# 32 KB weight rows, attention units among the last projection chunk, and a shared last norm in a two-layer mixer and expert kernel

### What does this kernel compute?

```python
for layer in range(DEPTH):
    x = _layernorm(DN_ALPHA * x + mixers[layer](x), *norms1[layer])
    x = _layernorm(DN_ALPHA * x + _hier_moe(x, *moes[layer]), *norms2[layer])

def _nsa_mixer(...):          # layer 1; layer 0 is a gated convolution and a linear recurrence
    z = x @ w_in              # q, three pairs of k and v, gate logits
    ...                       # rope; compressed k and v by a two-layer MLP
    o = gb[..., 0:1] * o_c + gb[..., 1:2] * o_s + gb[..., 2:3] * o_w
    return o @ w_out

def expert_block(args):
    xb, eb = args
    h = jax.nn.silu(xb @ w_gate[eb]) * (xb @ w_up[eb])
    return h @ w_down[eb]
```

### What was edited?

It has three parts.

1. Gate and up of an expert lie interleaved in HBM, so that one load of 4 MB fills two neighbouring slots with rows of 32 KB. Down stays as it is. The last two experts' gate and up come in two loads that hold four of the eight k of both.
2. In the mixer of layer 1 the last projection chunk (4, for the second half of the queries) is cut into pieces of two or four k, and the first scores, the compression and the first three transposes run between them. The other engines' order follows: the rotation of those queries, their transposes and the compressed scores come later. kT and the probability tiles P move from the work area into the ring slot of unit 2, so that slot is refilled only after the last attention product, and the order of the expert loads in layer 1 follows.
3. The last norm is written anew: statistics of both halves first, then VectorE and ScalarE each take part of the centring and scaling, and GpSimd multiplies and adds the parameters for two of the four tiles. The square root's table is loaded ahead of the second norm of each layer.

```diff
+        nmr = par[:, 0:NT]
...
-        kT = w_(0, 1024).rearrange("p (a b t) -> p a b t", a=2, b=2)
+        spare = ring[:, (MIX_BASE[1] + 2) % RING, :]
+        kT = spare[:, 0:1024].rearrange("p (a b t) -> p a b t", a=2, b=2)
...
-        P = w_(10752, 1536).rearrange("p (n s) -> p n s", n=3)
+        P = spare[:, 1024:2560].rearrange("p (n s) -> p n s", n=3)
...
-        SC = [0, 1, 2, 6]
+        SC = [2, 6, 1, 0]
         OB = [5, 7, 5, 7]
-        VALUES_AT = {9: (0,), 10: (1,), 11: (2,), 12: (3,), 13: (4,), 14: (5,), 15: (6,), 16: (7,), 18: (8,), 20: (9,), 22: (10,)}
-        EVAC_AT = {11: 0, 13: 1, 17: 2}
+        VALUES_AT = {10: (0,), 11: (1,), 12: (2,), 13: (3,), 14: (4,), 15: (5,), 16: (6,), 17: (7,), 18: (8,), 20: (9,), 22: (10,)}
...
+                d = a[f"l{L}_expert_w_down"]
+                gu = a[f"l{L}_gate_up"]
                 if type(e) is int:
-                    return [w[e].rearrange("(p k) c -> p k c", p=128) for w in (g, u, d)]
-                return [w[bass.ds(e, 1)].rearrange("o (p k) c -> p (o k) c", p=128) for w in (g, u, d)]
+                    return [gu[e], d[e].rearrange("(p k) c -> p k c", p=128)]
+                return [gu[bass.ds(e, 1)].rearrange("o p n c -> p (o n) c"), d[bass.ds(e, 1)].rearrange("o (p k) c -> p (o k) c", p=128)]
 
...
+                def load_in(n, src):
+
+                    s = slot_of(n)
+                    sp.dma_start(ring[:, s:s + 2, :], src).then_inc(full[s], 16)
+
+                for e, k in ([(0, 0), (0, 1), (1, 0)] if L == 0 else [(0, 0), (1, 0), (0, 1)]) + [(1, 1), (2, 0), (2, 1)]:
+                    for src in (expert_srcs(L, e)[k],):
+                        n = EXP_BASE[L] + 3 * e + 2 * k
                         m = n - RING - MIX_BASE[L]
-                        if m >= 0:
+                        if m >= 0 or (k == 0 and m == -1):
+                            m += 1 - k
                             if L == 0:
                                 sp.wait_ge(*((S["z0_done"], 2 * m + 2) if m < 5 else (S["resid_ps"], m - 2)))
                             else:
-                                sp.wait_ge(*((S["z1_done"], 2 * m + 2) if m < 5 else
+                                sp.wait_ge(*((S["z1_done"], 2 * m + 2) if m in (0, 1, 3, 4) else
                                              (S["pv_done"], 4) if m < 7 else (S["resid_ps"], 8 + m - 4)))
-                        load(n, src)
-
-                def expert_loads(e, r, parts=(0, 1, 2)):
+                        (load, load_in)[k == 0](n, src)
...
+                        (load, load_in)[k == 0](EXP_BASE[L] + 3 * r + 2 * k, src)
...
+                    s, src = slot_of(EXP_BASE[L] + 3 * r), expert_srcs(L, e)[0]
+                    sp.dma_start(ring[:, s:s + 2, 0:2048], src[:, :, 0:2048]).then_inc(S[f"half_{e}"], 16)
+                    sp.dma_start(ring[:, s:s + 2, 2048:4096], src[:, :, 2048:4096]).then_inc(full[s], 16)
...
+            g, b = gb_view(1, 1)
+            pool.wait_ge(S["gb2_loaded"], 64)
+            for t in range(NT):
+                pool.wait_ge(S["fin_z"], (1, 3)[t])
+                h = 1 - t
+                xs, cs = x_tok[:, t, 512 * h:512 * h + 512], slice(512 * h, 512 * h + 512)
+                pool.tensor_tensor(xs, xs, g[:, cs], ALU.mult).then_inc(S["fin_scaled"], 1)
+                pool.wait_ge(S["fin_scaled"], t + 1)
+                pool.tensor_tensor(xs, xs, b[:, cs], ALU.add).then_inc(S["x_ready"], 1)
 
...
+                def project_in(c, t, ks=range(KT)):
 
                     w = unit(MIX_BASE[1] + c)
-                    if c >= 2:
+                    b = 7 if (c, t) == (4, 1) else 2 * (c % 2) + t
+                    if c >= 2 and b != 7 and ks[0] == 0:
                         pe.wait_ge(S["z1_evac"], 2 * (c - 2) + t + 1)
-                    for k in range(KT):
-                        last = mm(bank[2 * (c % 2) + t][:, :], xT1[:, k, 128 * t:128 * t + 128], w[:, k, :],
+                    for k in ks:
+                        last = mm(bank[b][:, :], xT1[:, k, 128 * t:128 * t + 128], w[:, k, :],
                                   start=(k == 0), stop=(k == KT - 1))
-                    last.then_inc(S["z1_done"], 1)
+                    if ks[-1] == KT - 1:
+                        last.then_inc(S["z1_done"], 1)
 
                 def turn_c(n):
 
...
-                project_in(4, 0)
-                project_in(4, 1)
...
+                project_in(4, 0, range(0, 2))
...
                 def scores(p):
 
                     if p == 0:
-                        pe.wait_ge(S["z1_evac"], 10)
                         pe.wait_ge(S["kT_ready"], 2)
                         pe.wait_ge(S["qT_evac"], 1)
+                    if p == 1:
+                        pe.wait_ge(S["z1_evac"], 9)
...
                     if n >= 2:
                         pe.wait_ge(S["pt_evac"], n - 1)
                     if n < 2:
-                        pe.wait_ge(S["qT_evac"], 4)
+                        pe.wait_ge(*((S["qT_evac"], 2), (S["gl_evac"], 4))[n])
...
+                scores(0)
+                project_in(4, 0, range(2, 4))
+                compress()
+                project_in(4, 0, range(4, KT))
+                project_in(4, 1, range(0, 2))
+                scores(1)
+                turn(0)
+                project_in(4, 1, range(2, 4))
+                turn(1)
+                project_in(4, 1, range(4, 6))
+                turn(2)
+                project_in(4, 1, range(6, KT))
+                pe.wait_ge(S["z1_rope"], 9)
+                pe.wait_ge(S["vbd_ready"], 2)
+                pe.wait_ge(S["kc_evac"], 2)
+                turn_q(0, 1, 5)
+                scores(2)
+
+                for n in range(3, UNITS):
                     if n % 2 and n // 2 + 2 < UNITS // 2:
                         scores(n // 2 + 2)
+                    if n == 4:
+                        pe.wait_ge(S["z1_rope"], 10)
+                        pe.wait_ge(S["qT_evac"], 3)
+                        turn_q(1, 1, 5)
                     turn(n)
-                    if n == 1:
+                    if n == 4:
+                        scores_c(0)
                         scores_c(1)
-                    if n == 8:
+                    if n == 9:
                         pe.wait_ge(S["pc_ready"], 1)
...
+                if q % 2:
+                    fn(exp_warm[:, :], eps, ACT.Sqrt).then_inc(S["act_step"], 1)
...
+                    if q == 3:
+                        act.wait_ge(S["fin_scale"], t + 1)
+                        for h in ((1,), (1, 0))[t]:
+                            fn(x_tok[:, t, 512 * h:512 * h + 512], bank[2 * t + h][:, :], ACT.Identity, scale=rstd[:, t:t + 1],
+                               bias=nmr[:, t:t + 1]).then_inc(S["fin_z"], 1)
...
-                chunk(4, 0)
-                chunk(4, 1)
...
-                evac_q(1, 1, 3)
                 exps(1)
+                chunk(4, 0)
                 exps(2)
                 for n in range(UNITS):
                     evac(n)
                     if n + 3 < UNITS:
                         exps(n + 3)
-                    if n == 1:
+                    if n == 0:
+                        chunk(4, 1)
+                        evac_q(0, 1, 5)
+                    if n == 2:
+                        evac_q(1, 1, 5)
+                    if n == 4:
...
+            def last_norm():
+
+                g, b = gb_view(1, 1)
+                for t in range(NT):
+                    for h in range(2):
+                        dve.wait_ge(S["resid_ps"], 12 + 2 * t + h + 1)
+                        step(v.bn_stats(stats[:, t, h, :], bank[2 * t + h][:, :]))
+                    settle()
+                    v.bn_aggr(mv[:, t, :], stats[:, t, :, :].rearrange("p h s -> p (h s)")).then_inc(S["var_ready"], 1)
+                    dve.wait_ge(S["var_ready"], 6 + t + 1)
+                    dve.wait_ge(S["sd_ready"], 6 + t + 1)
+                    step(v.reciprocal(rstd[:, t:t + 1], sd[:, t:t + 1]))
+                    settle()
+                    v.scalar_tensor_tensor(nmr[:, t:t + 1], mv[:, t, 0:1], -1.0, rstd[:, t:t + 1], ALU.mult, ALU.mult).then_inc(S["fin_scale"], 1)
+                dve.wait_ge(S["gb2_loaded"], 64)
+                xs = x_tok[:, 0, 0:512]
+                step(v.scalar_tensor_tensor(xs, bank[0][:, :], mv[:, 0, 0:1], g[:, 0:512], ALU.subtract, ALU.mult))
+                settle()
+                v.scalar_tensor_tensor(xs, xs, rstd[:, 0:1], b[:, 0:512], ALU.mult, ALU.add).then_inc(S["x_half"], 1)
+                dve.wait_ge(S["fin_z"], 2)
+                xs = x_tok[:, 1, 512:1024]
+                step(v.tensor_tensor(xs, xs, g[:, 512:1024], ALU.mult))
+                settle()
+                v.tensor_tensor(xs, xs, b[:, 512:1024], ALU.add).then_inc(S["x_half"], 1)
+
...
+                maxes(0)
+                maxes(1)
+                own_rows()
                 scales(0)
-                for n in range(UNITS):
+                scales(1)
+                rotate_q(1, 0)
+                maxes(2)
```

(101 more changed lines are left out.)

9 lines of the change are left out of this document (removed).

### What does the profiler show before the change?

One profiled execution on the slowest core, in us unless ns is written; L12 is line 12 of the kernel. 1 busy time (PEld: TensorE's weight loads), 2 busy tenths in 40 slices (PEclk: granted clock), 3 DMA queues, 4 the chain that ended last, 5 costly groups with the idle time before them and its releaser, 6 DMA issues.

```text
span 1246.6 us, 14766 instructions
## 1 busy us (share of the span) xinstructions
PE 1188.0 (95%) x5612; PEld 524.2 (42%) x5612; DVE 275.9 (22%) x816; ACT 207.0 (17%) x482; POOL 83.6 (7%) x125
## 2 busy tenths in 40 slices
PE   9999999999997999999999899999999999999895
PEld 7876533333332333334446557533333333333331
DVE  3424311111111111113234736211111111111113
ACT  1401111011101111011124732210111011011111
POOL 0000100000000000000100430100000000000000
PEclk9999999999998999999999899999999999999998
DMA  9984599999999999999993036799999999999994
GB/s 353 408 328 169 217 422 411 429 428 427 427 428 427 428 428 427 428 423 405 327 301 138 1 117 227 286 396 428 429 429 428 428 428 427 427 428 428 428 422 182
DMA packets 52525, 452.54 MB, mean 363 GB/s; under 512 B 4368, under 2 KB 8528, under 8 KB 26880
## 3 DMA queue, kind: packets, MB, share of 16 engines
q1 hardware_dynamic: 49056, 440.55, 86.0%
q0 software_dynamic: 2704, 9.23, 2.2%
q10 hardware_dynamic: 720, 2.12, 0.4%
HBM read 448.74 MB, written 3.15 MB: 362 GB/s over the span
## 4 chain that ended last, share of the span: by engine, by line
PE 76%; DMA 13%; ACT 4%; DVE 3%; issue 2%; SPq 1%; POOL 0%; DVEq 0%; POOLq 0%; ACTq 0%
PE bank L782 29%; PE bank L793 14%; PE bank L802 8%; DMA ring<-in_l_expert_w_up 6%; PE bank L541 6%; DMA ring<-in_l_expert_w_down 5%; PE bank L486 4%; PE bank L513 4%; ACT work L1134 2%; PE bank L504 1%; PE bank L870 1%; SPq L332 1%; DMA work<-x_rows,ints 1%; PE bank L669 1%; PE bank L652 1%
## 5 line engine op out<-in xcount | busy, mean ns | idle before, releaser
L782 PE MATMUL bank<-ring,work 128*64 128x512 f32 x1024 | 456.0, 598 | 16.6 <-DMA ring<-in_l_expert_w_up 9.0
L783 PE MATMUL bank<-ring,work 128*64 128x512 f32 x1024 | 456.2, 598 | 0.0
L782 PEld LDWEIGHTS bank<-ring,work 128*64 128x64 f32 x1024 | 135.6, 137 | 321.3 <-issue 315.0
L793 PE MATMUL bank<-ring,work 128*64 128x512 f32 x512 | 232.2, 596 | 6.8 <-DVE work L1595 4.4
L794 PE MATMUL bank<-ring,work 128*64 128x512 f32 x512 | 232.3, 597 | 0.0
L1595 DVE TENSOR_TENSOR work<-work,bank 128x256 f32<-128x256 f32 x64 | 27.0, 421 | 619.7 <-ACT work L1126 619.7
L802 PE MATMUL bank<-work 64*128 64x512 f32 x512 | 127.2, 615 | 9.9 <-DVE work L1623 2.1
L783 PEld LDWEIGHTS bank<-ring,work 128*64 128x64 f32 x1024 | 135.5, 137 | 0.0
L793 PEld LDWEIGHTS bank<-ring,work 128*64 128x64 f32 x512 | 69.8, 138 | 152.0 <-issue 146.8
L1130 ACT ACTIVATE work<-bank 128x512 f32<-128x512 f32 x62 | 37.0, 597 | 582.0 <-PE bank L783 582.0
L435 POOL COPY work<-work 128x512 f32 x62 | 38.1, 615 | 797.5 <-PE bank L783 753.1
(11 more groups left out here) (240 smaller groups left out, 747.5 us busy)
## 6 DMA issues: line engine op xcount, KB each, us to landing
ring<-in_l_expert_w_down SPq DMA_DIRECT2D x64, 2048.0 KB, 27.5
ring<-in_l_expert_w_gate SPq DMA_DIRECT2D x60, 2048.0 KB, 20.6
ring<-in_l_expert_w_up SPq DMA_DIRECT2D x60, 2048.0 KB, 24.6
ring<-in_l_w_in SPq DMA_DIRECT2D x9, 2048.0 KB, 20.8
ring<-in_l_expert_w_gate SPq DMA_DIRECT2D x8, 1024.0 KB, 30.6
ring<-in_l_expert_w_up SPq DMA_DIRECT2D x8, 1024.0 KB, 31.7
ring<-in_l_w_out SPq DMA_DIRECT2D x2, 2048.0 KB, 20.9
ring<-in_l_w_out SPq DMA_DIRECT2D x8, 512.0 KB, 15.8
```

The costliest lines, as they stand in the source:

```text
L782: mm(bank[4][0:64, :], window[:, k, :], wg[:, k, :], start=(k == 0), stop=(k == KT - 1))
L783: last = mm(bank[4][64:128, :], window[:, k, :], wu[:, k, :], start=(k == 0), stop=(k == KT - 1))
L793: mm(bank[6][0:64, :], hin[:, k, :], wd[:, k, 0:512], start=(k == 0), stop=(k == 3))
```

### How long did it take before?

| | |
|---|---|
| median of three runs | 1247.55 us (1247.37 to 1248.99) |
| profiled execution, its time and its span | 1248.63 us, 1246.6 us |
| TensorE busy (matmul) | 1188.0 us, 95% |
| VectorE, ScalarE, GpSimd busy | 275.9, 207.0, 83.6 us |
| read from HBM | 448.74 MB |
| chain of waits, by engine | PE 76%, DMA 13%, ACT 4%, DVE 3% |
| an expert's period on TensorE where no load is waited for (964.65 to 977.79 us) | 13.1 us |
| chunk 4 of the input projection in layer 1 | 654.9 to 668.7 us |
| first expert of layer 1 begins; its slots are freed | 783.2 us; 791.5 us |
| last attention product (the ring slots are freed) | 740.7 us |
| GpSimd product of two 128x512 tiles (line 412) | 1.04 us |

### What was expected?

It took both expert stages to be bound by the weight stream, with time taken off attention moving the end equally. Sum: 1247.5 - 2 (rows) - 5 (attention) - 1.5 (last norm) = 1239 us, range 1233 to 1244.

### Did it help?

About level: a run takes 0.35% more time than it did.

The changed kernel took 1251.26 us (median of 16 runs, 1249.10 to 1259.56), the kernel before 1248.53 us (16 runs, 1245.55 to 1253.27): ratio 1.0035, 95% interval 1.0019 to 1.0051. It is slower by about 0.35%, where 1239 us was forecast. A ratio here compares all runs of both kernels, so it need not be the quotient of their medians (1.0022): between the medians the loss is 2.7 us, by the ratio it is 4.4 us.

A forecast was written before the change was run, and what follows sets the result against it.

The forecast's parts named there:

- 32 KB rows: Expert weight loads: doubling the row gains 0.4%, perhaps 3 us over some 780 us of saturated stream; 2 us counted.
- attention: Second layer's mixer: units start earlier, the last projection chunk fills TensorE's gaps; 5 us counted of 8.
- the last norm: Kernel's end: a table load of 1.28 us and VectorE's last two pairs of passes leave the path; 1.5 us gained.
- The prediction's own way to the slower side: Attention: waits behind VectorE's rotations cost TensorE 4 us more than it fills, larger rows gain nothing: about 1250 us; slower 0.03.

### Why was the prediction wrong?

It forecast 1239 us as the sum of three gains: 2 us by 32 KB rows, 5 us in attention, 1.5 us in the last norm. The kernel got slower: 2.7 us between the medians, 4.4 us by the ratio of 1.0035. In the two profiled executions the terms were -4.8, +6.7 and +0.5 us, together +2.4. The main cause is the new attention order, which lost 6.7 us where 5 were to be gained.

**Attention: the step that failed, and the main cause of the result.** The step was "the change starts the units earlier and fills the gaps with the 14 us of the last projection chunk; VectorE and ScalarE keep all their work, so I count 5 of the 8". With the attention order alone, on the kernel before, the time rose by a ratio of 1.0040 (1.0022 to 1.0058; 5.0 us); with it alone put back, the changed kernel had a ratio to before of 0.9976 (0.9955 to 0.9998; 3.0 us faster). The stretch from the last projection chunk or the compression to the last attention product, with the same 596 matmuls, went from 85.7 to 92.4 us. Two things were missed.

First, the gaps aren't where the chunk was put. Three transposes fit among its pieces, and all of its 14 us are spent by 678.35 us. What came behind was as serial as before: the last queries' evacuation, their rotation, their transposes, the tile of unit 4. TensorE waited 0.74 us for transposed queries, 2.94 us for the rotation and 1.02 us for the tile. The waits moved; they weren't filled.

Second, the chunk had done other work where it stood. Before, it ran ahead of the compression's 7 us, and VectorE rotated the last queries at 662.7 and 669.5 us, after idle times of 5.0 and 4.5 us, hidden under TensorE's own work. TensorE's and VectorE's timelines of the kernel before (start us, us, engine, line, operation [idle before <- what ended it]):

```profile
654.85 13.90 PE L541 MATMUL bank<-ring,work 128*128 128x512 f32 x32
668.68 7.13 PE L601 MATMUL bank<-ring,work 128*64 128x256 f32 x64
```

```profile
662.65 0.43 DVE L1321 TENSOR_TENSOR work<-work 128x256 f32<-128x256 f32 x1 [5.03 <-ACT work L994]
...
669.52 0.43 DVE L1321 TENSOR_TENSOR work<-work 128x256 f32<-128x256 f32 x1 [4.51 <-ACT work L994]
```

And of VectorE in the changed kernel:

```profile
682.65 0.42 DVE L1386 TENSOR_TENSOR work<-work 128x256 f32<-128x256 f32 x1
```

With the chunk dealt out, the queries arrive later, and the last rotation (682.65 to 685.0 us) falls among the row maxima, with TensorE waiting. "Keeps all its work" was true; that the work lost its cover wasn't seen.

These waits cost twice. TensorE, busy for 4.3 of the 9 us from 678 us, was granted 1.2 GHz from 686.2 us on for 17.1 us (6.8 us before), and the compressed scores took 6.9 instead of 3.8 us. Of the 6.7 us, 4.6 are busy time at the lower clock and 2.1 are idle. With 12 and 4 idle matmuls in the two waits, and nothing else changed, the stretch took 89.2 us and the kernel had a ratio to before of 1.0002 (0.9983 to 1.0022). The other 3.4 us of that stretch are, by its rows, 2.2 us in which TensorE did no work of the kernel (7.4 for 5.2 us, the 3.9 us of idle matmuls counted in) and 1.3 us by which that work took longer (81.8 for 80.5 us). The clock still fell there, at 692.4 us for 10.2 us, though TensorE had been busy for 7.9 of the 9 us from 680 us and was running the compressed scores; why it fell then isn't shown. Moving the rotation ahead of the maxima moved the wait to the next tile (3.27 us) and gave 2.1 us back (stretch 90.3 us), and dealing the compressed scores out in two halves made it worse (94.1 us), so no single bad place in the order was found whose mending gives all the time back.

The page *TensorE: Matmul & The Clock Gate* of the Trainium skill, under "What's actually happening", says that the array's clock is gated by how busy the engine has been recently. The traces agree for the fall behind the waits, which filler of the fitted size put off from 686.2 to 692.4 us; the fall at 692.4 us came behind a nearly full TensorE, so there the timeline's busy time doesn't show the reason.

The prediction's own way to the slower side (new waits in order behind VectorE's rotations, 4 us) named the right place, and it should have had far more weight: no row showed that the chunk would fill the gaps at the right time. That its total of about 1250 us lies near the result is luck. It had the larger rows at nothing and the norm at a gain of 1.5 us, and it left out the clock, which took 4.6 us where the new waits took 2.1.

**32 KB rows: the mechanism right, the size within what the executions scatter.** Packets of 16 KB took a median of 614 ns, packets of 32 KB 1215 ns, so a doubled row saves 13 ns, about three times the fixed cost of 4.5 ns estimated from the 2 KB rows; and windows of 360 us in the two expert stages rose from 428 to 430 GB/s. Both stages stayed bound by the stream. From the loads that follow the first expert to the last scatter, layer 0 took 2.5 us less (1.45 us ahead became 3.91 us ahead) and layer 1 2.3 us less (2.5 us behind became 0.17 us behind): together 4.8 us, not 2. But this is one pair of executions. The same two spans took 884.3 and 884.9 us in the two kernels profiled with 16 KB rows, and 879.5 to 884.3 us in the six with 32 KB rows: 0 to 4.8 us less than before, 2.7 us on average. The kernel with the larger rows and the new norm, and the old attention, was 3.0 us faster by its ratio (0.2 to 5.6). So the rows gain some 3 us, with wide play, and hid part of the attention's loss.

**The last norm: wrong sign.** The step was that GpSimd's products of 1.04 us each would end the work 1.5 us earlier. The table load of 1.28 us did leave the path. But the sharing was priced with GpSimd's time from another stage. The end of the last norm in the changed kernel, in its timeline (start us, us, engine, line, operation):

```profile
1239.62 1.26 POOL L477 TENSOR_TENSOR x_tok<-x_tok,work 128x512 f32<-128x512 f32 x1
1240.25 1.18 DVE L1287 SCALAR_TENSOR_TENSOR x_tok<-x_tok,rstd,work 128x512 f32<-128x512 f32 x1
1241.11 1.44 POOL L475 TENSOR_TENSOR x_tok<-x_tok,work 128x512 f32<-128x512 f32 x1 [0.23 <-ACT x_tok L993]
1241.35 1.75 DVE L1290 TENSOR_TENSOR x_tok<-x_tok,work 128x512 f32<-128x512 f32 x1
...
1242.63 1.59 POOL L477 TENSOR_TENSOR x_tok<-x_tok,work 128x512 f32<-128x512 f32 x1
1243.13 1.63 DVE L1292 TENSOR_TENSOR x_tok<-x_tok,work 128x512 f32<-128x512 f32 x1
```

VectorE's two last passes take 1.75 and 1.63 us, where a pass of that shape took 0.69 us in attention (line 1484), and GpSimd's take 1.26, 1.26, 1.44 and 1.59 us where 1.04 was assumed. The last pass ends 10.9 us after the last scatter begins, at 1244.8 us; before it was 10.4 us, and 8.9 us was forecast. From the last scatter to the end of the span it is 13.5 us for 12.9. The kernel with the new norm and the old attention has 13.6 us, the one with the old norm and the new attention 12.9 us, so this is the norm's own.

The page *SBUF — State Buffer* of the Trainium skill, under "Who interferes with whom", says that a `tensor_tensor` of VectorE with both inputs in SBUF contends with GpSimd's reads, and calls the ports that the two share an exclusive lock. The trace agrees: VectorE's pass issued at 1241.35 us ends 0.55 us after GpSimd's ends at 1242.55 us, and the pass issued at 1243.13 us ends 0.54 us after GpSimd's at 1244.22 us.

### What carries over to other kernels?

Work that fills a wait must still be there when the wait comes: before moving a block of matmuls, look up which other engines' work it covers where it stands, and place its pieces behind the last dependency of the chain, not in front of it (what these traces suggest; no kernel with the chunk placed so was run). Count a wait of TensorE of a few microseconds with what may follow it at half clock; here that was 4.6 us beside 2.1 us of idle time. Where a stage is bound by its stream, price the stream by its own rows: larger rows gained some 3 us, while the last norm's whole rewriting cost 0.5 us.

### What did the runs show of the hardware?

- A filler can be too long. For waits of 2.94 and 1.02 us, idle matmuls of 5.5 and 1.95 us left the stretch 0.9 us shorter and the kernel no faster; idle matmuls of 2.8 and 1.1 us left the stretch 3.2 us shorter. It has to be sized from the wait's own row.
- Loads from HBM reached 430 GB/s over 360 us on this one core. The page *DMA: Bandwidth & Descriptors* of the Trainium skill, under "Where 436 GB/s comes from", puts the ceiling of the SBUF side at 435 GB/s, with which this agrees, and says that for loads from HBM a limit of about 358 GB/s per core binds. With one core at work the measurement is a fifth above that, and the measurement decides.
- VectorE and GpSimd, given float32 tiles of 128x512 in SBUF at the same time, took 1.63 and 1.75 us (VectorE) and 1.44 and 1.59 us (GpSimd) each. Passes of that size took 0.69 and 1.04 us in attention, 1.73 us one after the other, so by this estimate the two together are hardly faster.
